# Splitting eight inner column tiles five and three instead of four and four in an expert stage

**Trace summary.** The page is one execution under the profiler, slowest core; times in us unless marked ns, Lnnn a source line. Parts: engine busy times, 40 slices in busy tenths (PEclk is TensorE's granted clock), DMA queues, the critical chain, the costliest instruction groups (busy, mean ns, idle before and its releaser), DMA issues. The chain is left out here.

```text
span 2032.1 us, 51829 instructions
## 1 busy us (share of the span) xinstructions
PE 1616.0 (80%) x20898; PEld 1107.1 (54%) x20899; DVE 918.4 (45%) x2313; ACT 241.3 (12%) x633; POOL 265.7 (13%) x515
## 2 busy tenths in 40 slices
PE   5999988787676658359988689689799889897665
PEld 4888787674453234336655356456466556564321
DVE  3253255557866737744433234234334334333218
ACT  1211211154450000100000000000000000000000
POOL 2000000132024000001111011111111111111030
PEclk8999999695788679569998799889899999998766
DMA  9652100416002435459999999999991989979983
GB/s 333 230 183 64 38 12 20 183 53 269 1 1 75 176 138 216 187 208 411 410 413 414 414 396 396 415 412 411 413 410 63 413 327 413 411 313 411 416 302 125
DMA packets 132048, 533.17 MB, mean 262 GB/s; under 512 B 19611, under 2 KB 36048, under 8 KB 97474
## 3 DMA queue, kind: packets, MB, share of 16 engines
q1 hardware_dynamic: 110426, 474.66, 59.2%
q0 software_dynamic: 19952, 56.76, 7.4%
q10 hardware_dynamic: 1600, 0.79, 0.2%
HBM read 509.20 MB, written 24.95 MB: 263 GB/s over the span
## 5 line engine op out<-in xcount | busy, mean ns | idle before, releaser
L2860 PE MATMUL ps<-wgu,xTm 128*32 128x256 f32 x10112 | 607.5, 398 | 96.2 <-DMA wgu<-in_moe_wgu 84.0
L2860 PEld LDWEIGHTS ps<-wgu,xTm 128*32 128x32 f32 x10112 | 401.2, 115 | 291.5 <-issue 157.1
L2928 DVE STREAM_TRANSPOSE gs<-ps 128x256 f32<-128x256 f32 x158 | 71.1, 450 | 446.6 <-PE ps L2860 446.6
L2873 PE MATMUL ps<-wd,aT 128*32 128x256 f32 x2528 | 163.3, 401 | 77.8 <-issue 44.3
L597 PE MATMUL ps<-hT,w_ring 128*128 128x260 f32 (+2 forms) x768 | 174.9, 389 | 2.0 <-DVE hT L640 2.0
L2873 PEld LDWEIGHTS ps<-wd,aT 128*32 128x32 f32 x2528 | 92.4, 114 | 145.9 <-issue 119.8
L597 PEld LDWEIGHTS ps<-hT,w_ring 128*128 128x128 f32 (+2 forms) x768 | 140.9, 185 | 31.8 <-issue 4.5
L2821 POOL COPY gidx<-rowtok 128x1 int32 (+1 forms) x79 | 14.3, 181 | 825.9 <-DVE xTm L2921 825.9
L2954 DVE COPY orow<-ps 128x256 f32 x79 | 33.6, 425 | 195.9 <-PE ps L2873 195.9
L2905 ACT ACTIVATE ones<-hx 128x128 f32<-128x128 f32 x79 | 24.5, 310 | 747.6 <-DVE hx L2932 747.6
L2817 POOL DMA_INDIRECT xg<-h_dram,gidx x79 | 79.6, 1007 | 64.6 <-POOL gidx L2821 64.6
(11 more groups left out here) (664 smaller groups left out, 1846.0 us busy)
## 6 DMA issues: line engine op xcount, KB each, us to landing
wgu<-in_moe_wgu SPq DMA_DIRECT2D x128, 2048.0 KB, 25.1
wd<-in_moe_wd SPq DMA_DIRECT2D x32, 2048.0 KB, 34.4
room<-in_moe_wd SPq DMA_DIRECT2D x16, 2048.0 KB, 31.9
mixT<-in_moe_wd SPq DMA_DIRECT2D x16, 2048.0 KB, 31.9
ada_ring<-in_w_ada SPq DMA_DIRECT2D x11, 2048.0 KB, 8.9
w_ring<-in_w_in SPq DMA_DIRECT2D x10, 1024.0 KB, 6.1
outbuf<-orow POOLq DMA_DIRECT2D x79, 128.0 KB, 8.1
outbuf<-zD SPq DMA_DIRECT2D x8, 512.0 KB
```

Source lines behind the costliest of these rows:

```text
L2860: m = pe.matmul(ps[32 * c:32 * c + 32, p, 0:256].rearrange("r (s j f) -> r s j f", s=2, j=4), xT[:, k, :], blocks[:, :, p, :, c, :], start ...
L2873: m = pe.matmul(ps[32 * c:32 * c + 32, 6, 0:256], aT[:, k, :], wd[b][k // 4][:, k % 4, 256 * c:256 * c + 256], start=(k == 0), stop=(k == ...
L2928: v.transpose(gs[:, p], ps[:, p, 0:256]).then_inc(gu_ev, 1)
```

**Old kernel.**

| what | value |
|---|---|
| median of three runs | 2034.58 us (2033.42 to 2035.71) |
| the profiled execution: its span | 2032.1 us |
| TensorE matmul busy | 1616.0 us (80%) |
| VectorE busy | 918.4 us (45%) |
| HBM over the whole span | 263 GB/s |
| expert stage, first gate/up matmul to last down product | 892 to 1953 us |
| transfers in that stage | mostly 410 to 418 GB/s; below that in the stretches of the next row |
| windows of 20 us with a DMA share under 0.9 | 900 to 920, 1520 to 1580, 1620 to 1660, 1800 to 1820 |
| chunks whose gate/up begins between a wait for weights and the next transfer that TensorE releases | 10 (1464 to 1570), 4 (1607 to 1645), 4 (1780 to 1819) |

**Task.**

```
def expert_block(args):
    rows, e = args
    gu = x[rows] @ wgu[e] + bgu[e]              # 1024 -> 2048 (gate 1024, up 1024)
    gt, up = jnp.split(gu, 2, axis=-1)
    gt = jnp.minimum(gt, 7.0)
    up = jnp.clip(up, -7.0, 7.0)
    return ((up + 1.0) * gt * jax.nn.sigmoid(1.702 * gt)) @ wd[e] + bd[e]   # 1024 -> 1024
```

**Patch.** Bank 0 and the first half of the activations get five of the eight inner tiles (320 columns of gate and up for each matmul in place of 256), bank 1 and the second half three (192 columns). The tiles that hold the two halves are laid out anew. The first half of the down product adds five contraction tiles up and the second three. The down weights still come in two halves of four tiles; since the fifth tile lies in the second of them, the first half of the down product now waits for both.

```diff
+N_K = (5, 3)
+FIRST_K = (0, 5)
...
-                    blocks = wgu[b][:, k].rearrange("p s (u j c f) -> p s u j c f", u=2, j=4, c=BLK)
+                    blocks = wgu[b][:, k].rearrange("p s (j c f) -> p s j c f", j=KD, c=BLK)[:, :, FIRST_K[p]:FIRST_K[p] + N_K[p]]
                     for c in range(BLK):
-                        m = pe.matmul(ps[32 * c:32 * c + 32, p, 0:256].rearrange("r (s j f) -> r s j f", s=2, j=4),
-                                      xT[:, k, :], blocks[:, :, p, :, c, :], start=(k == 0), stop=(k == KD - 1))
+                        m = pe.matmul(ps[32 * c:32 * c + 32, p, 0:64 * N_K[p]].rearrange("r (s j f) -> r s j f", s=2, j=N_K[p]),
+                                      xT[:, k, :], blocks[:, :, :, c, :], start=(k == 0), stop=(k == KD - 1))
...
             def down(p, b, i, g):
-                pe.wait_ge(d_in[b][p], 16 * i + 16)
+                if p == 0:
+                    pe.wait_ge(d_in[b][0], 16 * i + 16)
+                    pe.wait_ge(d_in[b][1], 16 * i + 16)
                 pe.wait_ge(a_ok, 2 * g + p + 1)
                 pe.sem_inc(pe_go, 1)
-                for k in range(4 * p, 4 * p + 4):
+                for k in range(FIRST_K[p], FIRST_K[p] + N_K[p]):
...
             def activate(p, e, g):
                 q = 2 * g + p
-                h = hx[:, p]
+                n = N_K[p]
+                h = half_of(hx, p)
...
-                v.transpose(gs[:, p], ps[:, p, 0:256]).then_inc(gu_ev, 1)
+                v.transpose(rows, ps[:, p, 0:64 * n]).then_inc(gu_ev, 1)
...
-                TT(aT[:, 4 * p:4 * p + 4, :], h[:, 4:8, :], sg[p], ALU.mult).then_inc(a_ok, 1)
+                TT(aT[:, FIRST_K[p]:FIRST_K[p] + n, :], h[:, n:2 * n, :], sg[p], ALU.mult).then_inc(a_ok, 1)
```

More of the change, by code:

```diff
@@ L2661, in _ @@
             v.wait_ge(b_mm, 1)
-            bT = biasT[:].rearrange("p e (q s c) -> p e q s c", q=2, s=2)
             for q in range(2):
                 for i in range(2):
-                    c = 8 * i + 4 * q
-                    L(v.tensor_copy(bT[:, :, q, i, :], ps[:, 7, c * E:(c + 4) * E].rearrange("p (c e) -> p e c", e=E)))
+                    c, n, at = 8 * i + FIRST_K[q], N_K[q], 2 * FIRST_K[q] + i * N_K[q]
+                    L(v.tensor_copy(biasT[:, :, at:at + n], ps[:, 7, c * E:(c + n) * E].rearrange("p (c e) -> p e c", e=E)))
             v.wait_ge(g_cst, 1)
@@ L2763, in block_experts @@
     xT = sbt(ctx, "xTm", [128, KD, SLOTS])
-    gs = sbt(ctx, "gs", [128, 2, 256])
-    hx = sbt(ctx, "hx", [128, 2, 8, SLOTS])
-    sg = [G["ones"][:].rearrange("p (c r) -> p c r", c=4), sbt(ctx, "sg1", [128, 4, SLOTS])[:]]
+    gs = sbt(ctx, "gs", [128, 2 * KD * SLOTS])
+    hx = sbt(ctx, "hx", [128, 2 * KD, SLOTS])
+    sg = [sbt(ctx, "sg0", [128, N_K[0], SLOTS])[:], G["ones"][:, 0:N_K[1] * SLOTS].rearrange("p (c r) -> p c r", c=N_K[1])]
+    half_of = lambda z, p: z[:, 2 * FIRST_K[p]:2 * (FIRST_K[p] + N_K[p])]
     aT = sbt(ctx, "aT", [128, KD, SLOTS])
@@ L2904, in sigmoid @@
                 act.wait_ge(sg_in, 2 * g + p + 1)
-                nc.scalar.activation(sg[p], hx[:, p, 0:4, :], ACT.Sigmoid, scale=1.702).then_inc(sg_ok, 1)
+                nc.scalar.activation(sg[p], half_of(hx, p)[:, 0:N_K[p], :], ACT.Sigmoid, scale=1.702).then_inc(sg_ok, 1)
             nc.scalar.preload_act_table(ACT.Sigmoid)
@@ L2924, in activate @@
                 q = 2 * g + p
-                h = hx[:, p]
-                b = biasT[:, ds(e, 1), 8 * p:8 * p + 8].rearrange("p a c -> p (a c)").unsqueeze(2).broadcast_to((128, 8, SLOTS))
+                n = N_K[p]
+                h = half_of(hx, p)
+                b = half_of(biasT[:, ds(e, 1), :].rearrange("p a c -> p (a c)"), p).unsqueeze(2).broadcast_to((128, 2 * n, SLOTS))
+                rows = gs[:, 64 * FIRST_K[p]:64 * (FIRST_K[p] + n)]
                 v.wait_ge(bank_mm, q + 1)
-                v.transpose(gs[:, p], ps[:, p, 0:256]).then_inc(gu_ev, 1)
+                v.transpose(rows, ps[:, p, 0:64 * n]).then_inc(gu_ev, 1)
                 v.wait_ge(gu_ev, q + 3)
-                TT(h, gs[:, p].rearrange("p (a n) -> p a n", a=8), b, ALU.add).then_inc(t_rd, 1)
+                TT(h, rows.rearrange("p (a n) -> p a n", a=2 * n), b, ALU.add).then_inc(t_rd, 1)
                 v.wait_ge(t_rd, q + 3)
@@ L2933, in activate @@
                 v.wait_ge(sg_in, q + 1)
-                TS(h[:, 4:8, :], h[:, 4:8, :], -7.0, 1.0, ALU.max, ALU.add).then_inc(v_own, 1)
+                TS(h[:, n:2 * n, :], h[:, n:2 * n, :], -7.0, 1.0, ALU.max, ALU.add).then_inc(v_own, 1)
                 v.wait_ge(v_own, 2 * q + 1)
-                TT(h[:, 4:8, :], h[:, 4:8, :], h[:, 0:4, :], ALU.mult).then_inc(v_own, 1)
+                TT(h[:, n:2 * n, :], h[:, n:2 * n, :], h[:, 0:n, :], ALU.mult).then_inc(v_own, 1)
                 v.wait_ge(v_own, 2 * q + 2)
                 v.wait_ge(sg_ok, q + 1)
-                TT(aT[:, 4 * p:4 * p + 4, :], h[:, 4:8, :], sg[p], ALU.mult).then_inc(a_ok, 1)
+                TT(aT[:, FIRST_K[p]:FIRST_K[p] + n, :], h[:, n:2 * n, :], sg[p], ALU.mult).then_inc(a_ok, 1)
             v.wait_ge(x_in, 16)
```

**Predicted.** TensorE's chunks set the pace where transfers idle, elsewhere the weights do. 11 us saved, less about 7 us at four waits and 2 to 3 us at the last expert: about 2 us net, 2032.5 us, range 2026.5 to 2038.5.

**Effect.** Run time stayed within half a per cent, up by 0.37%.

The changed kernel is slower: a median of 2042.62 us over six runs (2040.35 to 2046.66) beside 2034.20 us for the kernel before (2031.39 to 2036.94). The ratio is 1.0037, with a 95% interval of 1.0021 to 1.0053. (The ratios in this document are those on record with the runs, and differ a little from the quotients of the medians.)

What follows compares the result with a forecast made beforehand.

Steps and rivals of the forecast that it cites:

- this mechanism: First down half waits for both halves of the down weights: 2.16 us follow the last transfer, 1.73 us of it new.
- its four places ahead of the last expert: Where TensorE leaves a wait for weights and then sets the pace: 1171, 1462, 1605 and 1777 us, about 7 us in all.
- the slow clock in its own rows: At the last expert, 32 matmuls took 3.41 us after the wait; another 2 to 3 us added ahead of the combine stage.
- 0.55 us a chunk and 18 chunks: Saving where TensorE sets the pace, plus a little at 900 and near 1220 us: 11 us.
- the gap between the two halves of the down product: TensorE's 0.89 us wait for bank 1's activations closes: first half takes 2.16 us, activations come about 0.3 us sooner.
- kept the pace by columns: Assumed for the matmuls of five and three tiles: the same 54 ns for 256 columns, scaled by columns.
- the new gap ahead of the down product: Bank 0's chain grows by about 0.3 us, so the first down half starts about 0.35 us late.
- The slower kernel that the forecast allowed for: Narrow matmuls off the column pace or a 0.6 us gap: 0.25 us saved a chunk, 5 us in all; 2039 us.
- a wait near 1171 us: One of four waits for weights where the moved work, 1.73 us of it new, was to cost; about 7 us together.

**Why the prediction was wrong.**

The prediction said 2032.5 us with a range of 2026.5 to 2038.5; the kernel takes 2042.62 us, 8.4 us more than before (ratio 1.0037, 1.0021 to 1.0053).

**The main cause** of the slower kernel is the wait for both halves of the down weights ahead of the first half of the down product. With that wait alone taken apart again, so that only the fifth tile waits for the second weight half, the kernel took 2031.41 us, a little less than the 2035.61 us of the kernel before in the same comparison; with that wait alone put into the kernel before, it took 2050.65 us. The prediction had this mechanism, and three of its four places ahead of the last expert rightly, but it priced it at the work moved behind the wait: 1.73 us at each, 32 matmul records of 54 ns. That is the step that failed first. The three waits cost 4.1, 3.4 and 2.5 us, 10.1 us in place of 5.2 us, because TensorE, which used to run half of the down product in that time, now idled 4.0 us and more; the granted clock fell to 0.50 (1.2 GHz), at two of the waits while TensorE idled and at one about 1 us after it had resumed, and the 64 records of the whole down product behind the wait took 5.1 to 5.9 us where 54 ns each make 3.46 us. With the wait filled by extra matmuls, so that at one place it idled only 0.65 us, the clock stayed at 1.00 and they took 3.45 us. The prediction had the slow clock in its own rows (32 records in 3.41 us at the last expert), and used it there alone, where it said 2 to 3 us and 2.2 us were measured.

This step alone does not carry the forecast out of its range. In the expert stage (first gate/up matmul to last copy of a result) the forecast's terms, about 9.5 us lost and 11 us gained, miss the measured 7.6 us more by some 9 us: the waits make about 2.7 us of that (4.9 us too little at three of them, 1.7 us too much at a fourth, and little at the end), the gain 3.4 us and a term left out 2.9 us.

**The gain was smaller than forecast.** The forecast was 0.55 us a chunk and 18 chunks, 11 us with a little added. A chunk became 0.46 us shorter (11.26 to 10.80 us): the gap between the two halves of the down product closed as forecast, matmuls of 320 and 192 columns together kept the pace by columns, and the new gap ahead of the down product was 0.44 us in place of the 0.35 us forecast. That 0.35 us does not follow from the figures given for it, a chain of 2.27 + 0.3 us against 2.6 us in which bank 1 is filled; what the trace adds to the chain's 2.52 us is 0.25 us from the end of bank 0's filling to the chain's start (by 67.5 ns a record, an estimate scaled by columns) and 0.26 us from its end to the down product. The slower kernel that the forecast allowed for, with narrow matmuls off the pace or a gap of 0.6 us, is therefore not what happened. And only 15 chunks counted: the last chunk of each of the three stretches that TensorE paces has released its transfers before its gap comes. The three stretches gave 7.6 us, of which some 0.8 us is no merit of the split: in the kernel before the clock was still low in one chunk's gate/up there.

**Left out: the later release of the buffers.** Bank 1, whose reads free the gate/up buffers, starts after five eighths of the gate/up, so the first transfer of the next weights is issued 5.38 us after that chunk began, in place of 4.74 us. Where the transfers had run dry all later weights come later by that; three times, it and what followed it made 2.9 us. It belongs to the split: with five and three but only the fifth tile waiting, the issue came at 5.38 us too and the three arrivals 1.6 us later in all, and with four and four and the wait for both halves at 4.74 us and 0.5 us. Where the changed kernel's further 1.2 us comes from stays open.

**Counted in vain:** a wait near 1171 us, in the forecast one of the four, moved the arrival of later weights by only 0.2 us in the changed kernel; the transfers idle only about 3 us behind it, and the shorter chunks seem to have covered its cost.

The sum in the expert stage: waits and end +12.3 us, releases +2.9 us, chunks -7.6 us, so 7.6 us more.

**What to carry to other kernels.**

When a change moves work from in front of a wait to behind it, price more than the work: ask how long the engine now idles, and whether TensorE's granted clock stays up behind that. An uneven split that crosses a buffer's boundary can make a whole stage wait for a transfer that only its last piece needs; put the wait at the piece (here that turned +0.4% into -0.2%). And where a producer refills what the engine has read, check which read comes last: making the first share larger delays the first release.

**What the runs showed of the hardware.**

In the waits looked at, 1.37 us of idling (kernel before) and 0.65 us (wait filled with extra matmuls) left the granted clock at 1.00, and behind 4.02, 4.24 and 6.73 us (changed kernel) it was or fell to 0.50. In between it went either way: it fell behind 2.34 us with only the fifth tile waiting and behind 2.54 us at one place of the kernel with the filled wait, but not behind 2.52 us at another place of that kernel, nor behind 2.95 us in the kernel before, where 32 records still took 1.93 us. So at two such waits of one execution, 2.52 and 2.54 us long, the 64 records behind them took 3.45 and 5.14 us. The fall need not come while the engine idles: behind 4.24, 2.54 and 2.34 us of idling the first matmuls still ran at 1.00, and the clock fell about 1.0, 0.9 and 1.3 us after they had started.

The profiled executions also differ ahead of the expert stage, in code that is nearly the same in all five: its first matmul came between 888.48 and 896.64 us. Against the kernel before, the spans of single profiled executions differ by +6.8 us (changed kernel), -4.7 us (only the fifth tile waiting) and +17.2 us (four and four, waiting for both), and the expert stage alone by +7.6, -0.6 and +14.1 us, where the medians differ by +8.4, -4.2 and +15.0 us. So neither replaces the repeated runs, and why the stage of the second is only 0.6 us shorter stays open. In the changed kernel the combine stage took 77.1 us from the last result's copy to the end of the span, in place of 79.0 us; that was not followed up.
